# The low part of the first key-weight chunk on VectorE instead of GpSimd

**Profiler page.** How to read it: one execution, slowest core, us unless ns; L and a number is a source line. 1 busy time by engine, 2 the same in 40 slices (tenths; PEclk the granted TensorE clock), 3 DMA queues, 4 the chain that set the end, 5 groups by cost and what they waited for, 6 DMA issues and landing times.

```text
span 125.4 us, 2183 instructions; the slowest of 8 cores (124.4 to 125.4 us)
## 1 busy us (share of the span) xinstructions
PE 119.5 (95%) x721; PEld 84.9 (68%) x721; DVE 76.5 (61%) x166; ACT 73.9 (59%) x148; POOL 59.5 (47%) x70
## 2 busy tenths in 40 slices
PE   5979999999999999999999999999999999999980
PEld 2428887588847869686898899984465366675650
DVE  1211884098000785977899899992999965735320
ACT  4274830875028993447279876990889199764300
POOL 0044820543760398924989987250588291400000
PEclk9999999999999999999999999999999999999999
DMA  3999999999999994992768039289999999900002
GB/s 87 169 270 278 307 320 278 273 371 290 297 319 311 357 289 160 259 225 96 206 163 199 22 92 241 88 265 188 326 284 283 291 346 344 247 35 0 5 0 84
DMA packets 11262, 27.18 MB, mean 217 GB/s; under 512 B 1393, under 2 KB 3825, under 8 KB 11121
## 3 DMA queue, kind: packets, MB, share of 16 engines
q1 hardware_dynamic: 10802, 26.69, 72.5%
q10 hardware_dynamic: 448, 0.34, 1.1%
HBM read 26.76 MB, written 0.26 MB: 215 GB/s over the span
## 4 chain that ended last, share of the span: by engine, by line
PE 88%; DMA 5%; DVE 2%; POOL 1%; issue 1%; ACT 1%; ACTq 0%; DVEq 0%; POOLq 0%
PE bank L1133 19%; PE bank L1142 13%; PE bank L1145 13%; PE bank L1143 13%; PE bank L1109 9%; DMA w_raw<-in_w 5%; PE bank L1357 3%; PE bank L1322 2%; PE bank L1329 2%; PE bank L1152 2%; PE bank L1156 1%; PE bank L1154 1%; PE bank L1227 1%; POOL w_lo L600 1%; PE bank L1229 1%; PE bank L1228 1%
## 5 line engine op out<-in xcount | busy, mean ns | idle before, releaser
L600 POOL TENSOR_TENSOR w_lo<-w_raw,w_hi 128x608 fp32r<-128x608 f32 (+2 forms) x23 | 30.1, 1318 | 35.5 <-ACT w_hi L663 35.3
L1142 PE MATMUL bank<-w_hi,hT_hi 128*128 128x480 f32 (+1 forms) x64 | 24.4, 381 | 0.0
L1145 PE MATMUL bank<-w_lo,hT_hi 128*128 128x480 f32 (+1 forms) x64 | 23.1, 361 | 0.8 <-POOL w_lo L600 0.8
L1143 PE MATMUL bank<-w_hi,hT_lo 128*128 128x480 f32 (+1 forms) x64 | 22.9, 358 | 0.0
L663 ACT ACTIVATE w_hi<-w_raw 128x608 fp32r<-128x608 f32 (+2 forms) x24 | 14.7, 620 | 12.2 <-PE bank L1133 9.7
L866 DVE SCALAR_TENSOR_TENSOR hT_lo<-xT_raw,gain,hT_hi 128x512 fp32r<-128x512 f32 x8 | 8.5, 1067 | 14.6 <-ACT hT_hi L663 14.6
L1145 PEld LDWEIGHTS bank<-w_lo,hT_hi 128*128 128x128 f32 x64 | 12.0, 188 | 2.3 <-POOL w_lo L600 1.4
L1142 PEld LDWEIGHTS bank<-w_hi,hT_hi 128*128 128x128 f32 x64 | 12.0, 188 | 2.2 <-issue 1.3
L1143 PEld LDWEIGHTS bank<-w_hi,hT_lo 128*128 128x128 f32 x64 | 12.1, 189 | 1.2 <-issue 0.2
L1004 DVE MAX8 top<-score 128x8 f32<-128x512 f32 x16 | 11.0, 689 | 0.2
L1133 PE MATMUL bank<-w_raw,own_raw 128*64 128x392 f32 (+1 forms) x64 | 10.9, 472 | 0.0
(11 more groups left out here) (207 smaller groups left out, 242.2 us busy)
## 6 DMA issues: line engine op xcount, KB each, us to landing
w_raw<-in_w SPq DMA_DIRECT2D x16, 512.0 KB, 10.0
w_raw<-in_w SPq DMA_DIRECT2D x8, 388.0 KB, 10.1
xT_raw<-in_xT SPq DMA_DIRECT2D x8, 256.0 KB, 7.4
w_raw<-in_w SPq DMA_DIRECT2D x8, 256.0 KB, 5.0
w_raw<-in_w SPq DMA_DIRECT2D x7, 192.0 KB, 8.1
memT_raw<-in_memT SPq DMA_DIRECT2D x1, 1024.0 KB, 7.5
home_uq<-in_w SPq DMA_DIRECT2D x2, 512.0 KB, 4.9
home_kidx<-in_w SPq DMA_DIRECT2D x2, 512.0 KB, 5.8
```

Source lines behind the costliest of these rows:

```text
L600: nc.gpsimd.tensor_tensor(lo_of(c), raw_of(c), hi_of(c).bitcast(F32), ALU.subtract).then_inc(lo_pool_ready, 1)
L1142: nc.tensor.matmul(bank, t_hi[:, k, tile(t)], hi[:, cols], start=(k == 0), stop=False)
L1143: nc.tensor.matmul(bank, t_lo[:, k, tile(t)], hi[:, cols], start=False, stop=False)
L1145: return closes(key, nc.tensor.matmul(bank, t_hi[:, k, tile(t)], lo[:, cols], start=False, stop=(k == KC - 1)))
```

**Timings so far.**

- time, median of 3: 127.56 us (127.51 to 127.74)
- profiled execution: time: 127.23 us
- its span, slowest core (all cores): 125.4 us (124.4 to 125.4)
- busy: TensorE, DVE, ACT, POOL: 119.5, 76.5, 73.9, 59.5 us
- granted TensorE clock: 0.995 to 1.0 on every core
- DMA: 27.18 MB, mean 217 GB/s

**Reference program.**

```python
h = rms_norm(x, g_in)                       # x: 512 x 1024
u = h @ w_in                                # one combined projection
(q_a, k_a, v_a, q_idx, k_idx, w_idx, z_a,
 c_q, c_kv, k_rope, z_b, q_m, z_m) = jnp.split(u, offsets, axis=-1)
y_a = dsa_attention(...)                    # top 128 of 512 keys by an indexer
y_b = mla_attention(...)                    # latent keys and values
y_m = memory_attention(...)                 # 256 memory tokens
y = concat([y_a * silu(z_a), y_b * silu(z_b), y_m * silu(z_m)])
return x + y @ w_out
```

**Modification.**

`weights.8` leaves the head of GpSimd's list and stands second in VectorE's, between `x.0` and `x.1`. Nothing else changes in the text. The counts that TensorE waits for are derived from the lists: for chunk 8 it waits for VectorE's semaphore `lo_ready`, for chunk 9 and on for the first and following counts of `lo_pool_ready`. The subtraction is the same on both engines.

```diff
     GPSIMD: """
-        weights.8 weights.9 weights.10 weights.11 weights.12 weights.13 weights.14 own_sum.0 x_sum.0 weights.15
+        weights.9 weights.10 weights.11 weights.12 weights.13 weights.14 own_sum.0 x_sum.0 weights.15
...
     VECTOR: """
-        x.0 x.1 x.2 add.1 x.3 x.4 own_scale.0 add.2 add.3 x.5 x.6 add.4 add.5 x.7 add.6 add.7 x_sum.0 own_sum.0
+        x.0 weights.8 x.1 x.2 add.1 x.3 x.4 own_scale.0 add.2 add.3 x.5 x.6 add.4 add.5 x.7 add.6 add.7 x_sum.0 own_sum.0
```

**Estimate beforehand.** The prediction took TensorE as the bound, busy 119.5 of 125.4 us; of its 0.82 us wait for the first low part of weights it took 0.75 us off: 127.56 - 0.75 = 126.8 us, range 126.55 to 127.4.

**Effect.** Run time stayed within half a per cent, down by 0.39%.

The kernel became faster: 126.94 us median (126.61 to 127.77, 21 runs) against 127.51 us (126.91 to 128.03, 21 runs) for the kernel before, timed beside it. In some executions of three of the kernels in this document the cores of a die show a mean granted clock of 0.82 to 0.91 and the time is 143 to 145 us; these are in none of the medians. The ratio is 0.9961 with a 95% interval of 0.9945 to 0.9977, so 0.50 us were won (0.29 to 0.70). The prediction had said 126.8 us with a range of 126.55 to 127.4.

A forecast was written before the change was run, and what follows sets the result against it.

The forecast's parts named there:

- The wait that was to go: TensorE at the first weight chunk's low part: product before ended 8.45 us, this one starts 9.27; all 0.82 us goes.
- VectorE's time: The moved subtraction, 608 columns on VectorE, should take about 0.77 us, against 1.48 us on POOL.
- VectorE's next work: Low part of x.1 on VectorE, which started at 8.79 us before the change, is not put off.
- That the result would be there before TensorE wants it: First weight chunk's low part on VectorE: ready at 7.60 + 0.03 + 0.77 = 8.40 us, before TensorE wants it.
- The sum: Whole kernel: 0.75 us comes off, 127.56 - 0.75 = 126.8 us.
- the second chunk's low part: On POOL, still in time for TensorE: ready at 11.3 us against a need of about 11.7.
- the third's: Third chunk's low part on POOL, still in time for TensorE: ready at 14.7 us against 15.2.
- The suspected loads: Rival: x tiles, own weights or chunks 16 and up land just in time, so TensorE waits; 127.6 us, no own chance.

**Why the prediction was right, and its size a little high.**

**The wait that was to go is the cause.** The prediction said that TensorE's only wait of size was the 0.82 us for POOL's low part of the first weight chunk, and that this comes off the end. The wait is gone from the lists, and from the start of the high part to the first product that needs the low part it is 1.59 us instead of 2.38 us. With the same subtraction on VectorE but one place later, behind the next tile of x, the kernel took 129.53 us against 127.41 us before, 0.5 to 1.0 us of it by the delay itself and the rest by a granted clock that fell on one core; with another subtraction of the same size moved instead (the third chunk's), it took 127.43 us. So neither the engine nor POOL's relief makes the gain, but the moment at which this one result is there: the main cause is the 0.79 us taken out between the weights' landing and TensorE's third product.

**VectorE's time** was forecast from shorter rows at 0.77 us; it took 0.79 us, and VectorE's next work, the low part of the second tile of x, was not put off: it began at 8.91 us, just behind its high part. That the result would be there before TensorE wants it was a little too good: on the core whose weights landed last TensorE took it up 0.06 us behind its end, 0.45 us behind the product before it instead of 0.22 us.

**The size was set too high.** The sum took 0.75 us off; 0.50 us (0.29 to 0.70) came. The step that was mis-sized is the slack of what TensorE needs next. The prediction judged from one core that the second chunk's low part (11.3 us against a need of 11.7) and the third's would come in time, and so that nearly all of the wait comes off the end. That held for the core with the latest weights: from the profile before to the profile after, the latest core reached its first product with own weights 0.68 us earlier (21.59 and 20.91 us). It did not hold for the others. The first chunk of weights lands at another time on each core (its high part began between 4.90 and 6.89 us before), and the kernel's time is that of the latest core. Where these weights land early, TensorE arrives ahead of POOL's second low part, ready at 11.1 to 11.6 us, and waits for it: 0.58 us on core 7 after, and 0.44 us on core 4 already before. Then seven of the eight cores meet the low part of the fourth tile of x, which ended on VectorE at 17.0 to 17.4 us and holds the first product with own weights 3.54 to 3.57 us behind it. The prediction did not look at this instruction, and it had set the pace of five cores already before the change. One of these, core 6, was as late as the core that the prediction read (125.4 us of span), because a tile of x had landed late.

So the change shortens the latest core and hardly the others. The slowest core had a span of 125.58 us on average over 17 executions of the kernel before (those beside the experiments) and 125.17 us over 21 of the kernel after; the average over all cores went from 124.84 to 124.77 us. How often the latest core is one that the change can't help was not measured, and one profiled execution of each kernel doesn't tell; that this takes the step from 0.68 to 0.50 us is an inference.

**The suspected loads did not take the missing part.** The prediction named loads that land just in time as the likely loss. With the second and third chunks' low parts moved to VectorE as well, the kernel took 126.44 us, ratio 0.9911 to the kernel before: the missing part was held by POOL and by VectorE beside it. The loads come next. After the change one core lost 0.2 us at a tile of x near 25 us, but it had been the earliest. With all three low parts moved the slowest core lost 0.4 us there, and with the first and third moved one core lost 1.1 us, 0.6 us of it waiting for such a tile, and became the slowest.

**What to carry to other kernels.**

When the bound engine hardly stops behind the start, look for its first wait, and read it on every core: the time is that of the latest core, and cores that started early show the next bound already. A wait taken out yields at most the slack of what comes next on the same engine, so list the ready time and the time of need for each input, small ones such as the fourth tile's low part too. When a subtraction can run on either of two engines, what counted here was when its result is there, and not which engine had less to do.

**What the runs showed of the hardware.**

**A stop of 2 us, and half the clock behind it.** With the low part of the first weights one place later, TensorE of one core stood for 2.03 us and then ran at a granted clock of 0.54 for 3.4 us, near the lower of its two levels, 1.2 of 2.4 GHz, with products 0.40 us apart instead of 0.22; that added 1.56 us. The other seven cores stopped for 1.20 to 1.92 us at the same product and went on at full clock. Each of the four runs had one such core in eight (mean clock 0.981 to 0.986), and it set the time; in the 21 runs of the kernel after the change no core was below 0.994. Only one of these four cores has a trace, and what decides which core it is was not tested. The Trainium skill, page "TensorE: Matmul & The Clock Gate", section "Part 1: The HAM clock gate", says that the engine's clock is either 1.2 or 2.4 GHz, by how busy it has been, and that the moment of the change differs from run to run of the same kernel; the 0.54 here, and the one core in eight, fit that.

**VectorE and GpSimd on SBUF at once.** An addition of two SBUF tiles on VectorE took 0.68 us when it began ahead of GpSimd's subtraction and 1.58 us when it began behind GpSimd's start; the low part of the fourth tile of x took 1.99 us beside it, where that of other tiles took 0.75 us alone. It ended 0.54 to 0.56 us behind the end of GpSimd's low part of the fourth weight chunk on all eight cores in each of three kernels (core 7 after the change: 17.23 against 16.68 us; with all three low parts moved, core 4: 17.01 against 16.46; with the first and third moved, core 4: 16.72 against 16.17 us), although it began at 14.57 to 15.66 us. The Trainium skill, page "SBUF — State Buffer", section "Who interferes with whom", says that a VectorE instruction with two SBUF inputs contends with a GpSimd instruction that reads SBUF, and calls the port pair they share an exclusive lock; these ends agree. So the low part of the fourth tile of x, the bound after the change, would itself be set by GpSimd's low part of the fourth weight chunk, which runs beside it. With the third chunk's subtraction off GpSimd the fourth's ended at 15.65 to 16.45 us instead of 16.41 to 16.80, and the low part of x moved with it (16.20 to 16.99 instead of 16.96 to 17.35 us). Moving the fourth chunk's low part itself was not tried.
